# Where the transposes of a group's first softmax unit stand in TensorE's order, in two attention stages

### What is the reference?

```python
# first block: 6 query heads, 2 key heads, window +-128, a sink per head
scores = einsum('bnqkgd,bnskd->bnkgqs', qb, kb) + bias; m = max(scores.max(-1), sink)
p = exp(scores - m);  p = p / (p.sum(-1) + exp(sink - m));  out = p @ v
# second block, mixer A: 8 query heads, causal window 128, sink
# second block, mixer B: 8 heads, three dilated causal windows merged by their denominators
logits = where(valid, q @ k.T * dh**-0.5 + rel_bias, NEG);  pr = exp(logits - m);  o = pr @ v
```

### What was edited?

In `att_pe`, the transposes of a group's first unit (`turn_p(m + 1)` at m % 4 == 3) stood ahead of the `values` of the group before, and that unit's own turn only spread the denominators. Now every unit is transposed at its own turn: the first unit of a group behind the `values` of the group before, and ahead of its `spread`. Nothing else is changed; the instructions are the same in number.

```diff
             for m in range(s.n):
                 if m + 2 < s.n and (m % 4 or m == 0):
                     scores(m + 2)
-                if m % 4 or m == 0:
-                    turn_p(m)
-                else:
+                turn_p(m)
+                if m % 4 == 0 and m:
                     spread(m // 4 - 1)
                 if m % 4 == 3:
                     if m + 3 < s.n:
                         scores(m + 3)
-                        turn_p(m + 1)
                     values(m // 4)
```

### What did one profiled run look like?

The page is one execution under the profiler, slowest core; times in us unless marked ns, Lnnn a source line. Parts: engine busy times, 40 slices in busy tenths (PEclk is TensorE's granted clock), DMA queues, the critical chain, the costliest instruction groups (busy, mean ns, idle before and its releaser), DMA issues.

```text
span 3649.2 us, 40318 instructions
## 1 busy us (share of the span) xinstructions
PE 3380.4 (93%) x15863; PEld 2759.2 (76%) x15863; DVE 1175.2 (32%) x1812; ACT 763.8 (21%) x1366; POOL 1327.9 (36%) x949
## 2 busy tenths in 40 slices
PE   6968689999999999999999999888799999999977
PEld 4854467788887888888888888866677888888866
DVE  5889662533333213000012131365423000012133
ACT  3111262311111212000012130265412000012132
POOL 3321006233334673333336742200062333346643
PEclk8978899999999999999999999999999999999988
DMA  5524424311112322121123334434342111124232
GB/s 182 125 84 132 111 53 167 139 47 46 46 46 98 130 101 81 47 57 47 46 89 131 109 131 135 150 97 116 86 146 66 50 46 46 46 98 159 95 110 92
DMA packets 267614, 344.78 MB, mean 94 GB/s; under 512 B 25335, under 2 KB 209850, under 8 KB 267492
## 3 DMA queue, kind: packets, MB, share of 16 engines
q1 hardware_dynamic: 218968, 240.41, 22.2%
q10 hardware_dynamic: 43564, 85.46, 6.4%
q0 software_dynamic: 4960, 17.22, 1.5%
HBM read 290.18 MB, written 59.15 MB: 96 GB/s over the span
## 4 chain that ended last, share of the span: by engine, by line
PE 80%; DVE 11%; ACT 4%; issue 3%; DMA 1%; POOL 0%; ACTq 0%; DVEq 0%; SPq 0%; POOLq 0%
PE PS L868 73%; PE PS L1957 3%; DVE pl_ab L2069 1%; PE PS L804 1%; DVE pt L737 1%; ACT ph_ab L2006 1%; DMA w_raw<-w_up 1%; ACT pr_ab L1996 1%; PE PS L1942 1%; ACT act L711 1%; ACT act L759 1%; DVE oo L1487 0%; DVE h_lo L862 0%; DVE oy L1491 0%; DVE h_hi L860 0%
## 5 line engine op out<-in xcount | busy, mean ns | idle before, releaser
L273 POOL CAST w_hi<-w_raw 128x2048 fp32r<-128x2048 f32 x175 | 338.9, 1936 | 1676.1 <-DMA w_raw<-ffn_w_gu 608.6
L277 POOL TENSOR_TENSOR w_lo<-w_raw,w_hi 128x512 fp32r<-128x512 f32 x700 | 937.8, 1371 | 25.1
L868 PE MATMUL PS<-h_hi,w_hi 128*128 128x512 f32 x2482 | 801.1, 394 | 19.5 <-DVE h_lo L862 10.7
L868 PE MATMUL PS<-h_hi,w_lo 128*128 128x512 f32 x2482 | 794.2, 391 | 0.0
L868 PE MATMUL PS<-h_lo,w_hi 128*128 128x512 f32 x2482 | 794.1, 391 | 0.0
L868 PEld LDWEIGHTS PS<-h_hi,w_hi 128*128 128x128 f32 x2482 | 468.1, 189 | 120.1 <-DVE h_lo L862 15.9
L868 PEld LDWEIGHTS PS<-h_hi,w_lo 128*128 128x128 f32 x2482 | 468.4, 189 | 98.1
L868 PEld LDWEIGHTS PS<-h_lo,w_hi 128*128 128x128 f32 x2482 | 468.7, 189 | 94.8
L868 PE MATMUL PS<-w_hi,a_hi 128*128 128x512 f32 x1056 | 326.5, 391 | 11.0 <-DVE a_lo L934 7.2
L868 PE MATMUL PS<-w_lo,a_hi 128*128 128x512 f32 x1056 | 326.6, 390 | 0.0
L868 PE MATMUL PS<-w_hi,a_lo 128*128 128x512 f32 x1056 | 326.0, 390 | 0.0
(11 more groups left out here) (307 smaller groups left out, 3334.2 us busy)
## 6 DMA issues: line engine op xcount, KB each, us to landing
w_raw<-ffn_w_gu SPq DMA_DIRECT2D x88, 512.0 KB, 5.0
w_raw<-ffn_w_down SPq DMA_DIRECT2D x88, 512.0 KB, 4.2
w_raw<-w_up SPq DMA_DIRECT2D x44, 512.0 KB, 5.0
w_raw<-w_down SPq DMA_DIRECT2D x44, 512.0 KB, 4.2
xs<-px ACTq DMA_DIRECT2D x40, 512.0 KB, 2.6
w_raw<-w_out SPq DMA_DIRECT2D x32, 512.0 KB, 4.4
w_raw<-w_in SPq DMA_DIRECT2D x28, 512.0 KB, 5.0
px<-xs ACTq DMA_DIRECT2D x7, 2048.0 KB, 10.5
```

The source lines that it names most:

```text
L273: e.tensor_copy(w_hi[b][:, 0:n], w_raw[b][:, 0:n]).then_inc(S("w_hi"), 1)
L277: op = e.tensor_tensor(w_lo[b][:, s], w_raw[b][:, s], w_hi[b][:, s].bitcast(F32), ALU.subtract)
L868: mm = e.matmul(o, a[ai], b[bi], start=start and first, stop=stop and end)
```

### How fast was the old version?

| | |
|---|---|
| median of 3 runs | 3651.07 us (3649.22 to 3657.4) |
| profiled execution: time, span | 3651.07 us, 3649.2 us |
| busy: PE, PEld, DVE, ACT, POOL | 93%, 76%, 32%, 21%, 36% |
| first attention, 453 to 545 us: PE, DVE, ACT busy | 75.82, 60.66, 61.04 of 92.00 us |
| second attention, mixer A, 2342 to 2448 us | 82.58, 64.37, 65.57 of 106.00 us |
| second attention, mixer B, 2448 to 2632 us | 149.85, 107.07, 104.58 of 184.00 us |
| granted TensorE clock in these three | 0.96, 0.87, 0.94 |

### Did it help?

Slower: a run takes 0.52% more time than it did.

The changed kernel takes 3672.39 us (median of 6 runs, 3670.05 to 3675.43), the kernel before beside it 3654.05 us (3649.22 to 3657.4): ratio 1.0052, 95% interval 1.0042 to 1.0062, or 15 to 23 us slower. The profiled execution took 3676.72 us, its span is 3674.6 us.

What follows compares the result with a forecast made beforehand. The prediction took a ring of TensorE, ScalarE and VectorE, none full, to bound the attentions. Moved transposes, 10.4 us less 1 to 1.5 us, or 14 us at median weight load, were summed as +10 us: 3661 us, range 3654 to 3668.

Steps and rivals of the forecast that it cites:

- the transposes stood in idle time and would move onto the chain product, copy, next group: At a group's end, four transposes ran before TensorE idled 0.55 us; moved, they end 0.42 us behind ScalarE's old copy start.
- a moved transpose costs 0.105 us, 99 blocks 10.4 us, less 1 to 1.5 us for eight fifth blocks: Units opening groups in both attentions: 28 plus 71 blocks at 0.105 us each, minus what eight fifth blocks give back.
- the fifth blocks let their products start 0.1 us earlier: In units with a fifth block, that transpose held the values product; moving it gives back about 0.1 us each.
- the delay goes down the ring unshortened: ScalarE's next copies and exponentials queue behind the late copy, so the ring passes on the full 0.105 us per block.
- the sum is blocks times 0.105 us, with nothing for the clock: Both attentions: 99 blocks x 0.105 = 10.4 us, less 1 to 1.5 us; 14 us at the median weight load; sum +10 us.
- The base: Time of the whole kernel before the change on which the forecast stood: 3651.07 us from three runs.
- The way to the other side: Second attention: product's VectorE waits, 22.7 us, halve while ScalarE's wait hides moved transposes, giving about 3640 us; faster had chance 0.06.

### Why was the prediction wrong?

The change costs 18.3 us (15 to 23), and the forecast was +10 us. Main cause: about 10.3 us are the order, since the moved transposes stand behind each group's values product and hold up ScalarE's first copy of the next group and TensorE's own work behind them. Of the rest, 4 to 9 us are TensorE running longer at its half clock in the two attentions, for which the forecast had no term. A ring is here the time from the end of one group's last low part to that of the next group; there are 42. A unit is one head's block of 128 queries over 1 to 8 blocks of keys, and four units make a group.

- *That the transposes stood in idle time and would move onto the chain product, copy, next group.* Right in the main. In the second attention ScalarE's wait there grew from 102.1 us (88.6 for products, 13.5 for transposes) to 115.9 us, while the product's matmuls waited 30.7 us for VectorE instead of 8.5. But the copy isn't the only way. In the 15 rings that a unit of one block opens, delaying the copy alone by 0.31 us, with one block copied twice, cost 0.00 to 0.02 us (7 of them at full clock) and the change 0.1 us: there VectorE waits for TensorE's next scores, which the moved transpose pushes back. Over all 42, delaying the copies alone by 13.0 us cost 5.9 us at full clock, and the change, which delays them by 12.8 us at full clock, 10.3 us. How the 10.3 us divide between the two ways in the other rings isn't measured.
- *That a moved transpose costs 0.105 us, 99 blocks 10.4 us, less 1 to 1.5 us for eight fifth blocks.* Too low, and these terms add up to about 9 us, not to the 10 that was forecast. At full clock a unit of 1, 2, 3 or 5 blocks moved the copy by 0.19, 0.29, 0.40 and 0.51 us, which is 0.105 us for each block up to the fourth and 0.08 to 0.10 us besides for each group, which the sum left out. In all the copies start 13.7 us later, 12.8 at full clock. That the fifth blocks let their products start 0.1 us earlier was right: 0.8 us in sum.
- *That the delay goes down the ring unshortened.* Not quite. The rings take 1.6 us back behind the copy and 0.8 us from products that start earlier. With four more transposes put ahead of the copy, each copy moved by 0.43 us and the rings by 0.00 to 0.40 us; mixer B's first halves swallowed it whole. With throwaway matmuls in TensorE's waits, so that every ring of both kernels ran at full clock, the change cost 10.3 us over 42 rings. That this lies by the forecast's 10 us is in part luck, since the two mis-sized steps cancel.
- *That the sum is blocks times 0.105 us, with nothing for the clock.* This is the step that failed: the same instructions did not take the same time. The granted clock of these stages stood at 0.87 to 0.96 before, and half-clock time in the attentions rose from 45.3 to 63.9 us. The products' own lengths hold 7.6 us more, and no product got more work. Against their forms with throwaway matmuls, all at full clock, the rings of the kernel before are 13.7 us longer (358.2 against 344.5, with 40.5 us at half clock) and those of the changed one 22.3 us (377.1 against 354.8, with 63.5), so 8.6 us of the difference between the two traces go with the clock. That is 0.34 to 0.35 us for a microsecond at half clock on average; in a mixer A ring that takes 5.9 us at full clock and 7.5 us with 3.4 us of it at half clock, it is 0.46. Over all runs, the granted clock of whole executions gives 281 us of half-clock time before (26 runs) and 292 us after (25 runs), 11 us more, which makes 4 to 5 us. Hence 4 to 9; up to 4 us of the median are left without an account, within the interval. Over these same runs, which were not all made side by side, the two kernels lie 15.9 us apart on average, 5.6 above the order's 10.3.
- *The base.* The forecast stood on 3651.07 us from three runs; beside the changed kernel the median was 3654.05 us. Of the 11.4 us by which 3661 missed, 3.0 are this.
- *The way to the other side: the product's waits, 22.7 us over 47 times, shrink.* They tripled. The 22.7 us were also read as more than they are: they count matmuls and weight loads one beside the other, and the matmuls alone waited 8.5 us, 23 times.

Why the clock falls longer is partly open. Making the moved transposes a second time in the wait ahead of the product left time and clock as they were (ratio to the kernel before 1.0042, interval 1.0025 to 1.0059), so the lost filling of that wait isn't it. Delaying only ScalarE's copy by 0.31 us lengthened full-clock rings by 5.9 us and brought 11.5 us more half-clock time: the same work spread over longer rings is the likelier cause, but its time (1.0026, 1.0015 to 1.0037) doesn't exclude the rings alone. Against it stands that the changed kernel with four more transposes ahead of the copy, whose full-clock rings are 10 us longer still, had 57.0 us of half-clock time in the attentions, not more than 63.9. Which order of work makes the clock fall stays open.

The trace agrees with the Trainium skill, "TensorE: Matmul & The Clock Gate", section "What's actually happening", that the clock gate has two states and that activity lifts the low one, which the page calls the default: the record holds 0.5 and 1.0 only, and the throwaway matmuls brought the attentions from 0.87 to 0.99 up to 0.99 to 1.00.

### To carry to other kernels

Work that stands in another engine's wait is free only there: moved behind the instruction that closes a ring, it costs a fixed part for each move too, not just its pitch (here 0.08 to 0.10 us beside 0.105 us a block). Delaying one engine alone shows whether the ring runs over it: here it did not in the rings that a unit of one block opens. Before adding up a ring, look whether the granted clock of the stage is below 1; if it is, time lost in the ring can come with a surcharge, and a pair of runs with throwaway matmuls in the waits separates the two. Price a change by rings at equal clock, and add the clock as a term with its own range.

### What did the hardware show that was not expected?

- Stages with TensorE busy for 77 to 84% of the time by its rows, in the kernels before and after, fell to half clock again and again. In one case it had idled 1.86 us ahead of the transposes at 2502.31 and was busy for 3.44 us of the 5.40 before the clock fell:

```profile
2498.00:2503.40 5.40, 3.44 (x25) 2.74 (x23) 4.04 (x9) 4.55 (x10) 0.00 (x0) 1.00 0.18 57
2503.40:2513.70 10.30, 8.59 (x28) 7.04 (x28) 3.42 (x9) 3.13 (x9) 1.27 (x1) 0.50 0.68 176
2513.70:2518.00 4.30, 4.30 (x28) 3.71 (x27) 1.69 (x4) 2.30 (x7) 0.00 (x0) 1.00 0.00 0
```

- Throwaway matmuls of 512 columns in TensorE's waits made both kernels faster: the kernel before by 13 to 15 us (ratios 0.9966 and 0.9960), the changed one from 1.0052 to 0.9978 of the kernel before. Throwaway transposes did not, though TensorE's rows show them as busy time; they stood in fewer places, so the two are not a clean pair.
